# Sixty of the 128 tiles of V multiplied as two fp32r parts in three products

## The diff under test

In tiles 2 and 3 of every group of four, up to tile 119 (60 tiles), ScalarE rounds the tile of V and the tile of products to fp32r, VectorE subtracts to get what the rounding left (in place of the f32 tile), and TensorE makes three fp32r products (high by high, high by low, low by high) where one plain f32 product stood. The shares of sparse steps per tile are as before.

```diff
@@ -1359,6 +1359,19 @@
 KEPT = 8
 V_TILES = list(range(KEYS - KEPT, KEYS)) + list(range(KEYS - KEPT))
 SPARSE_OPS = 2 * SPARSE * P - SIDE_ROWS
+SPLIT_V = 120
+
+
+def in_parts(n):
+
+    return n < SPLIT_V and n % 4 >= 2
+
+
+def parts_before(n):
+
+    return n // 4 * 2 + max(0, n % 4 - 2)
+
+
 RANK_AT, RANK_TILES = -9, 17
 HOT_AT, HOT_TILES = (28, 54, 79, 101), (20, 20, 18, 17)
 SIDE_AT, SIDE_TILES = 26, 74
@@ -1422,6 +1435,10 @@
     hn = at("s6_hn", [P, DC, HALF], F32, R0 + 16 * KB)
     ct = at("s6_ct", [P, CR, HALF], F32, R0 + 48 * KB)
     vt = [at(f"s6_vt{s}", [P, VG, D], F32, (F0, R0 + 64 * KB)[s]) for s in range(VR)]
+    v_lo = [at(f"s6_v_lo{s}", [P, VG, D], F32R, (F0, R0 + 64 * KB)[s]) for s in range(VR)]
+    v_hi = [at(f"s6_v_hi{s}", [P, D], F32R, F0 + (64 + 4 * s) * KB) for s in range(2)]
+    ct_lo = at("s6_ct_lo", [P, CR, HALF], F32R, R0 + 48 * KB)
+    ct_hi = [at(f"s6_ct_hi{s}", [P, HALF], F32R, F0 + o * KB) for s, o in enumerate((48, 50, 52, 60))]
     gr = [at(f"s6_gr{s}", [P, 2, HALF], F32, (R0 + 96 * KB if s < 2 else R0 + 8 * KB) + 4 * KB * s) for s in range(GR)]
     wr = [at(f"s6_wr{s}", [P, HALF // WT - 1, WG, WT], F32, (R0 + 104 * KB, F0 + 32 * KB)[s]) for s in range(2)]
     y = m.y
@@ -1483,6 +1500,8 @@
         g_in = [sem(f"s6_g_in{s}") for s in range(GR)]
         w_in = [sem(f"s6_w_in{s}") for s in range(2)]
         product = sem("s6_product")
+        v_rounded, v_split = sem("s6_v_rounded"), sem("s6_v_split")
+        ct_rounded, ct_split = sem("s6_ct_rounded"), sem("s6_ct_split")
         v_done, made = sem("s6_v_done"), sem("s6_made")
         dense_in, sparse_in = sem("s6_dense_in"), sem("s6_sparse_in")
         h2_ready, sq_ready, ss_ready, root, xn_ready, done, stored = (
@@ -1579,6 +1598,7 @@
                     load_w(n // WG + 2)
             back = m.h1.rearrange("k p t -> p k t")
             sp.wait_ge(product, KEYS - 4)
+            sp.wait_ge(v_done, SPLIT_V)
             k = 0
             for part in h1_dense:
                 n = part.shape[1]
@@ -1743,6 +1763,18 @@
                 pe.wait_ge(pw_free[s], UNITS * len(DENSE) // 2)
             for n in range(KEYS):
                 pe.wait_ge(v_in[n // VG % VR], 16 * (n // (VG * VR) + 1))
+                if in_parts(n):
+                    pe.wait_ge(v_split, parts_before(n) + 1)
+                    pe.wait_ge(ct_split, parts_before(n) + 1)
+                    hi, lo = v_hi[n % 2], v_lo[n // VG % VR]
+                    x_hi, x_lo = ct_hi[parts_before(n) % 4][:, :], ct_lo[:, n % CR, :]
+                    for c in range(DC):
+                        d = slice(c * P, (c + 1) * P)
+                        pe.matmul(bank(c), hi[:, d], x_hi, start=False, stop=False)
+                        pe.matmul(bank(c), hi[:, d], x_lo, start=False, stop=False)
+                        mm = pe.matmul(bank(c), lo[:, n % VG, d], x_hi, start=False, stop=False)
+                    mm.then_inc(v_done, 1)
+                    continue
                 pe.wait_ge(product, n + 1)
                 for c in range(DC):
                     if n == 0:
@@ -1927,6 +1959,24 @@
                 act.wait_ge(w_stored[s], 16 * ((HALF // WT) // 2 - s))
                 act.wait_ge(g_stored[s], 16 * (KEYS - KEPT) // 2)
 
+            def round_product(n):
+                act.wait_ge(product, n + 1)
+                if n >= 8:
+                    act.wait_ge(v_done, n - 7)
+                act.activation(ct_hi[parts_before(n) % 4][:, :], ct[:, n % CR, :], ACT.Copy).then_inc(ct_rounded, 1)
+
+            def round_tile(n):
+                act.wait_ge(v_in[n // VG % VR], 16 * (n // (VG * VR) + 1))
+                if n >= VG:
+                    act.wait_ge(v_done, n - VG + 1)
+                act.activation(v_hi[n % 2][:, :], vt[n // VG % VR][:, n % VG, :], ACT.Copy).then_inc(v_rounded, 1)
+
+            for n in range(KEYS):
+                if in_parts(n):
+                    round_product(n)
+                if n >= 4 and n % 4 < 2 and in_parts(n - 2):
+                    round_tile(n - 2)
+
             def square(h, ks):
                 for k in ks:
                     act.wait_ge(h2_ready[h], k + 1)
@@ -2143,6 +2193,16 @@
                 dve.tensor_tensor(parts(ct[:, i % CR, 0:last]), parts(g[:, 0:last]),
                                   wr[i // WG % 2][:, :, i % WG, :], ALU.mult)
                 dve.drain().then_inc(product, 1)
+
+            def product_rest(n):
+                dve.wait_ge(ct_rounded, parts_before(n) + 1)
+                dve.tensor_tensor(ct_lo[:, n % CR, :], ct[:, n % CR, :], ct_hi[parts_before(n) % 4][:, :].bitcast(F32),
+                                  ALU.subtract).then_inc(ct_split, 1)
+
+            def tile_rest(n):
+                dve.wait_ge(v_rounded, parts_before(n) + 1)
+                dve.tensor_tensor(v_lo[n // VG % VR][:, n % VG, :], vt[n // VG % VR][:, n % VG, :],
+                                  v_hi[n % 2][:, :].bitcast(F32), ALU.subtract).then_inc(v_split, 1)
 
             for t in range(2):
                 dve.tensor_copy(count[:, :, t], m.iota[:, 0:TOPK])
@@ -2184,9 +2244,16 @@
             dve.wait_ge(side_done, SIDE_ROWS)
             for i in range(LEAD):
                 product_of(i)
+            for n in range(2, LEAD):
+                if in_parts(n):
+                    product_rest(n)
             for n in range(KEYS):
                 if n + LEAD < KEYS:
                     product_of(n + LEAD)
+                if n and in_parts(n + LEAD - 1):
+                    product_rest(n + LEAD - 1)
+                if n % 4 < 2 and in_parts(n + 2):
+                    tile_rest(n + 2)
                 while asked < sparse_by_v(n):
                     sparse(asked)
                     asked += 1
```

## The program it belongs to

```python
def block(args):
    hx, ex, wx = args                      # tokens, chosen experts, their weights
    u_sel = u_tab[ex]
    act = jax.nn.gelu(jnp.einsum('td,tjd->tj', hx, u_sel).astype(jnp.float32), approximate=False)
    coef = (wx * act).astype(hx.dtype)
    return jnp.einsum('tj,tjd->td', coef, v_tab[ex])
```

## The kernel as it stood

| what | value |
|---|---|
| median of 3 runs | 2950.88 us |
| span of the profiled execution | 2964.7 us |
| busy over the whole span: TensorE, VectorE, GpSimd, ScalarE | 94%, 76%, 42%, 29% |
| HBM traffic over the span | 307 GB/s, mean |
| pass over V, first and last product | 2007.8 and 2912.0 us |

### One profiled run, no edit

How to read it: one execution, slowest core, us unless ns; L and a number is a source line. 1 busy time by engine, 2 the same in 40 slices (tenths; PEclk the granted TensorE clock), 3 DMA queues, 4 the chain that set the end, 5 groups by cost and what they waited for, 6 DMA issues and landing times.

```text
span 2964.7 us, 31179 instructions
## 1 busy us (share of the span) xinstructions
PE 2795.0 (94%) x10124; PEld 1518.3 (51%) x10124; DVE 2245.3 (76%) x4581; ACT 865.7 (29%) x1715; POOL 1259.1 (42%) x1091
## 2 busy tenths in 40 slices
PE   6999889888999998999999989999999999999995
PEld 3677677667754444544554544544444444444442
DVE  5898666327789999999898967776777677767775
ACT  3223554222211114664664756820000000000004
POOL 1001111223254444444444444464566566556651
PEclk8999999999999999999999989999999999999998
DMA  5641111133499999999999998999999999999994
GB/s 202 248 171 43 44 36 68 68 121 100 135 406 381 383 375 343 393 377 377 386 355 377 367 396 321 417 408 400 401 404 403 408 395 394 406 406 399 404 389 191
DMA packets 282610, 911.47 MB, mean 307 GB/s; under 512 B 25808, under 2 KB 73168, under 8 KB 275152
## 3 DMA queue, kind: packets, MB, share of 16 engines
q0 software_dynamic: 147456, 536.94, 46.6%
q1 hardware_dynamic: 97648, 297.56, 26.7%
q10 hardware_dynamic: 37344, 74.98, 6.6%
HBM read 826.01 MB, written 83.36 MB: 307 GB/s over the span
## 4 chain that ended last, share of the span: by engine, by line
PE 31%; DMA 20%; DVE 10%; POOL 8%; issue 3%; ACT 2%; DVEq 1%; another core or an unknown queue 1%; SPq 0%; ACTq 0%; PEldq 0%; POOLq 0%
PE s_pu L1651 22%; DMA s_slot<-in_v,s_row 17%; POOL s_slot L1599 8%; DVE s_slot L2110 5%; PE s_pw L1688 3%; PE s_ps L1698 2%; DVE s_hB L2124 2%; DMA s_slot<-in_u,s_row 1%; DMA s_wr<-s_w 1%; PE s_pu L340 1%; PE s_pu L344 1%; PE s_pu L341 1%; DVEq L2145 1%; ACT s_hotw L1856 1%
## 5 line engine op out<-in xcount | busy, mean ns | idle before, releaser
L1651 PE MATMUL s_pu<-s_hn,s_ut 128*128 128x512 f32 x2304 | 1012.9, 596 | 5.4 <-ACT s_gst L1803 3.9
L1599 POOL DMA_INDIRECT s_slot<-in_v,s_row x512 | 620.4, 1212 | 390.3 <-DVE s_hB L2124 277.6
L2124 DVE SCALAR_TENSOR_TENSOR s_hB<-s_slot,s_dot,s_hB 128x1024 f32<-128x1024 f32 x469 | 593.9, 1284 | 248.9 <-DMA s_slot<-in_v,s_row 232.6
L1599 POOL DMA_INDIRECT s_slot<-in_u,s_row x512 | 504.0, 984 | 619.5 <-DVE s_slot L2110 510.3
L1651 PEld LDWEIGHTS s_pu<-s_hn,s_ut 128*128 128x128 f32 x2304 | 435.4, 191 | 536.4 <-issue 535.1
L2110 DVE SCALAR_TENSOR_TENSOR s_slot<-s_slot,s_ps 128x1024 f32<-128x1024 f32 x512 | 607.7, 1219 | 60.8 <-DMA s_slot<-in_u,s_row 32.3
L1755 PE MATMUL s_ps<-s_ct,s_vt 128*128 128x512 f32 x1024 | 460.3, 592 | 0.0
L1755 PEld LDWEIGHTS s_ps<-s_ct,s_vt 128*128 128x128 f32 x1024 | 194.6, 190 | 245.4 <-issue 245.4
L1856 ACT ACTIVATE s_hotw<-s_hot,s_rest 128x128 bf16<-128x128 bf16 x1024 | 308.5, 423 | 27.2 <-ACT s_gst L1803 21.7
L1933 ACT ACTIVATE s_sq<-y 128x512 f32<-128x512 f32 x16 | 8.9, 626 | 919.0 <-DVE y L2196 918.9
L1755 PE MATMUL s_pw<-s_ct,s_vt 128*128 128x512 f32 x512 | 248.1, 608 | 22.3 <-DMA s_vt<-in_v_tiles 22.3
(11 more groups left out here) (315 smaller groups left out, 2769.0 us busy)
## 6 DMA issues: line engine op xcount, KB each, us to landing
s_ut<-in_u_tiles SPq DMA_DIRECT2D x128, 512.0 KB
s_vt<-in_v_tiles SPq DMA_DIRECT2D x32, 2048.0 KB
s_g<-s_gst ACTq DMA_DIRECT2D x120, 256.0 KB
s_w<-s_wb ACTq DMA_DIRECT2D x15, 2048.0 KB
s_wr<-s_w SPq DMA_DIRECT2D x16, 1920.0 KB
s_gr<-s_g SPq DMA_DIRECT2D x60, 512.0 KB, 27.4
s_ada<-in_ada SPq DMA_DIRECT2D x48, 512.0 KB, 6.2
s2w_raw<-in_w_in SPq DMA_DIRECT2D x26, 512.0 KB, 4.0
```

The source lines that it names most:

```text
L1599: pool.indirect_dma_start(out=slot[s][:, :], out_offset=None, in_=io[kind], in_offset=bass.IndirectOffsetOnAxis(ap=row[b][:, j:j + 1], axi ...
L1651: mm = pe.matmul(pu[:, n % 2, :], ut[n % UR][:, k, :], hn[:, k, :], start=(k == 0), stop=(k == DC - 1))
L2124: dve.scalar_tensor_tensor(y, s, dot[b][:, j:j + 1], y, ALU.mult, ALU.add).then_inc(taken, 1)
```

## Expected

DMA bandwidth for the gathers was taken as the limit in the pass over V. TensorE's saved 79 us become waits and VectorE's added 120 us fill idle time: net 0, a few us lost, 2953 us, range 2928 to 2985.

## Timing with the edit

Run time went up by 0.56%.

The kernel with the change took 2965.36 us (median of 6 runs, 2957.97 to 2970.94) against 2946.41 us (median of 6) of the kernel before: a ratio of 1.0056, 95% interval 1.0040 to 1.0073, so it is slower by some 16 us (12 to 21). The profiled execution after took 2962.03 us with a span of 2960.3 us. The spans of the two profiled executions cannot be compared as a whole: the one of before had its pass over U end later than in every later trace (first product of V at 2007.8 us, after the change at 1984.7 us). The pass over V is compared by itself.

The account below looks back on a forecast made before the run.

Parts of the forecast that it names:

- That DMA, not TensorE, sets the pace: Pass over V: gathers bound by DMA bandwidth (share 1.03, 404 GB/s) end VectorE's work; TensorE just keeps up.
- The price of the products: TensorE, split tiles: three fp32r products 0.69 us against 0.855 us for a plain one, saving 79 us over 60 tiles.
- The price of the subtractions: VectorE, 60 split tiles: subtracting 512 and 1024 columns takes about 0.7 + 1.3 us, 120 us in all.
- That idle time takes them up but for a few us: VectorE's 120 us go into 224 us idle before gather steps; a few us lost where a ring slot is held.
- its strongest way to slower: VectorE leaves landed rows unread, GpSimd issues later, DMA is no longer full; a quarter of 120 us shows: 2981 us.
- That TensorE's saved time only becomes waits: Pass over V: bytes unchanged and DMA full, so TensorE's saved 79 us become TensorE waits.
- same: Outcome that the kernel's time stays as before, net 0 us; chance 0.37.
- slower: Outcome that the kernel's time rises; chance 0.35.

## Review

### Why the prediction held in its range and was short on the loss

**The main cause.** The change puts 60 subtractions of 1222 ns and 60 of 693 ns into VectorE's program, between the steps that use gathered rows and so free the slots of the gather ring, and makes TensorE wait for them. From the first to the last gather step on V (the stretch) VectorE is busy 97.1 us longer, its idle time takes 82.2 us of that, and 14.9 us lengthen the stretch (956.8 to 971.7 us); DMA falls from 400 to 393 GB/s for the same bytes. With the subtractions and the wait for them taken out, and rounding and fp32r products left, the kernel took 0.9996 of the time before (0.9982 to 1.0009): the whole loss is theirs. With the subtractions alone, on idle data and beside plain f32 products, it took 1.0025 (1.0013 to 1.0038), 7 us. With TensorE's wait for nearly empty subtractions alone it took 1.0014 (1.0001 to 1.0026), 4 us. With both it took 1.0048 (1.0034 to 1.0062), which agrees with the change, 1.0056 (1.0040 to 1.0073).

The traces' records of the 472 gathers of V (those of the 469 steps, and three that begin a sum) show where the work goes in. In the kernel without subtractions, as fast as the one before, rows landed 13.4 us after the start of GpSimd's gather instruction, and lay 0.66 us until VectorE's step (means). With the subtractions alone they lay 1.66 us and landed in 12.5 us: of the 1.0 us that the slot was held longer, 0.9 us came back as a faster landing. In the change they lay 1.50 us and landed in 12.8 us. GpSimd's waits for slots show none of this (241.9 us before, 240.2 us after).

**That DMA, not TensorE, sets the pace: right on TensorE.** The prediction read a DMA share of 1.03 at 404 GB/s and VectorE waiting only for gathered rows, and set the worth of a faster TensorE to zero. Without subtractions, TensorE was busy 67 us less in the stretch and the time did not move; the stretch was 956.8 us in both. So TensorE, busy for 929 of these 957 us, was not the limit. That DMA is rests on its share and on the landings that came faster where rows lay longer; no run changed the bytes or the number of slots, so this half is argued.

**The price of the products: right.** The estimate was 0.69 us for three fp32r products against 0.855 us for one plain product. In the trace of the change the triples of one tile start 0.68 us apart at a granted clock of 1.00:

```profile
2239.63 0.39 PE L1773 MATMUL s_ps<-s_ct_hi,s_v_hi 128*128 128x512 f32 x1
2239.86 0.39 PE L1774 MATMUL s_ps<-s_ct_lo,s_v_hi 128*128 128x512 f32 x1
2240.08 0.39 PE L1775 MATMUL s_ps<-s_ct_hi,s_v_lo 128*128 128x512 f32 x1
2240.31 0.39 PE L1773 MATMUL s_ps<-s_ct_hi,s_v_hi 128*128 128x512 f32 x1
```

The page "FP8 and Floating Point Precision" of the Trainium skill, section "TensorE Precision Notes", says that true FP32 makes four passes through the array; the trace agrees in size, as one plain product takes 0.855 us and one fp32r product 0.68 / 3 = 0.23 us, a ratio of 3.8.

**The price of the subtractions: right.** Estimated at 0.7 and 1.3 us, 120 us in all; measured 0.693 and 1.222 us, 115 us in all.

**That idle time takes them up but for a few us: too small.** The sum laid 120 us of subtractions into 224 us of VectorE's idle time and kept a few us (2 us in the forecast) for ring slots held back. With the subtractions alone, on idle data, the stretch grew by 7.1 us for 95.8 us of added busy time, 7%; in the change, where TensorE waits too, by 14.9 us for 97.1 us, 15%. Idle time of the engine that frees the buffers was not free room, even with 273 us of it: the steps that waited for rows fell from 221 to 139 between 2050 and 2910 us, so in the others the rows had landed first and their slot stayed taken. The prediction named this as its strongest way to slower, rows left unread, and priced it at a quarter of 120 us, 2981 us: the rows do lie longer, but the price was too high, as most of the delay came back in faster landings.

**That TensorE's saved time only becomes waits: a part was missed.** The prediction did not ask for whom TensorE would wait, and put that wait at nothing. It is the rest of the loss: 7 us with the subtractions alone, 14 us when TensorE also waits for them. Before, it took products that were made six tiles ahead; a split tile waits for a subtraction that VectorE makes two tiles ahead, behind all gather steps of earlier tiles. This timeline of the change from 2250 to 2268 us shows one such wait (start, duration, engine):

```profile
2251.97 3.60 PE L1787 MATMUL s_ps<-s_ct,s_vt 128*128 128x512 f32 x8
2255.33 1.28 DVE L2174 SCALAR_TENSOR_TENSOR s_hB<-s_slot,s_dot,s_hB 128x1024 f32<-128x1024 f32 x1 [3.87 <-DMA s_slot<-in_v,s_row]
...
2264.12 1.23 DVE L2204 TENSOR_TENSOR s_v_lo<-s_vt,s_v_hi 128x1024 fp32r<-128x1024 f32 x1
```

ScalarE had rounded that tile by 2243.1 us; VectorE, held 3.87 us by a landing, had five gather steps and two products of gelu and weight to do first and came to it at 2264.12, and TensorE stood from 2255.6 to 2265.4 us. The groups of four then end late, and V is loaded only when TensorE has done with a group. SyncE's issues of the change:

```profile
2278.07 0.35 SPq L1584 DMA_DIRECT2D s_vt<-in_v_tiles  x1
2278.52 0.89 SPq L1576 DMA_DIRECT2D s_gr<-s_g  x2
2309.09 0.35 SPq L1584 DMA_DIRECT2D s_vt<-in_v_tiles  x1
```

Before, loads of V in this part went out every 27.5 us; here they are 31.0 us apart. The windows of the change just before the second load (after the busy times of TensorE, its weight loads, VectorE, ScalarE and GpSimd: granted clock, DMA share, GB/s):

```profile
2304.00:2308.00 4.00, 4.00 (x20) 3.28 (x19) 3.88 (x6) 0.00 (x0) 2.98 (x2) 1.00 0.96 336
2308.00:2312.00 4.00, 4.00 (x13) 2.17 (x12) 4.00 (x5) 1.06 (x1) 3.08 (x4) 1.00 0.92 312
```

DMA falls to 336 and 312 GB/s where VectorE is busy for 3.88 and 4.00 of 4 us and no new load of V has been asked for. That could be how the wait adds to the work, but it is not shown. Of the 200 windows of 4 us from 2050 to 2850 us, 9 lie under 360 GB/s in the change, 5 before, 12 with the subtractions alone beside plain products and 18 beside fp32r products, so such windows do not go with the wait; and no run took this link away by itself. In the traces, what the wait adds sits in the landings (a mean of 12.8 us, against 12.5 us with the subtractions alone), not in rows that lie longer (1.50 against 1.66 us). Why the gathers land later with it stays open.

**The time.** 2953 us was forecast as likeliest, with 2928 to 2985 us as the range; "same" had the highest chance, 0.37, slower 0.35. 2965 us lies in the range and 0.56% above the time before. The range is 57 us wide, so a time inside it says little for a sum that allowed 2 us of loss where some 16 us were measured. That a faster TensorE is worth nothing here is what the prediction had right, and the runs show it.

### What to carry to other kernels

Where DMA is full, see which engine frees its buffers, and count added work on that engine as partly visible even when its idle time could hold it: here 7% of it came through by itself, and 15% with another engine waiting for it. Price a faster engine by the stage's limit, not by its own busy share, and ask how far ahead its new inputs are made: the wait for them cost 4 us by itself here, in an interval from 0 to 8, and some 7 us on top of the work. A chain of waits that runs along an engine at the end is no proof that the engine is the cause; shorten it and look.

### What the runs showed of the hardware

The DMA engines moved 399 to 400 GB/s on average over 957 us with gathers of 4 KB rows and bulk loads side by side. The page "DMA: Bandwidth & Descriptors" of the Trainium skill, section "Where 436 GB/s comes from", has about 358 GB/s for each core as the limit on the HBM side, half of what a stack gives to two cores, and 435 GB/s as that of the ports into SBUF. The kernel's one core moved more than the first, so that limit did not bind here, and less than the second.

At a DMA share of 1.02, where rows lay 1.0 us longer in their slots, gathers landed sooner: a mean of 12.5 us from the start of the gather instruction with the subtractions alone, 13.4 us without them.

TensorE's granted clock went with the gaps: 1.00 before from 2200 to 2300 us, where it never stood idle, and 0.93 in the same 100 us of the change. Around the wait from 2255.6 to 2265.4 us the windows of the change read (granted clock third from the right):

```profile
2256.00:2260.00 4.00, 0.00 (x0) 0.00 (x0) 3.79 (x5) 0.00 (x0) 2.18 (x2) 0.79 1.04 394
2260.00:2264.00 4.00, 0.00 (x0) 0.00 (x0) 3.24 (x4) 0.00 (x0) 3.39 (x3) 0.50 1.04 395
2264.00:2268.00 4.00, 2.56 (x6) 2.10 (x7) 3.88 (x4) 0.63 (x1) 3.04 (x3) 0.50 1.04 395
```

0.50 is the 1.2 GHz level, half of 2.4 GHz; from 2272 to 2292 us the windows read 1.00 again. Without the subtractions the lower clock cost nothing: the time was the same at a mean clock of 0.96 as before at 0.98.
